# Whole fp32 weights on the two column halves of TensorE in place of split fp32r parts

## The edit

`RAW` becomes 8; `w_hi`, `w_lo` and both passes over the weights go, and `PLAIN` with them. All operands become whole fp32 and half as wide. For an "own" unit, block 0 is multiplied with its 64 stationary columns into output partitions 0 to 63 and block 1 into 64 to 127 of the same bank; the upper and lower half, now sums over different rows of the weights, are added where hi and lo were. "two" and "one" units have one product per block and accumulator in place of three. The columns of x, of mem and of pm are made by ACT and DVE in turn, a bank each, in place of hi by ACT and lo by DVE. The bias row of the gates is one fp32 product of 16 rows on the first half. SP waits for PE alone.

```diff
-RAW = 4
-SPLIT = 4
+RAW = 8
...
-        w_hi = place("w_hi", [P, SPLIT, UC], F32R)
-        w_lo = place("w_lo", [P, SPLIT, UC], F32R)
-        xs = place("xs", [P, KT, 2, CHUNK], F32R)
+        xs = place("xs", [P, KT, CHUNK])
...
                 if t >= RAW:
-                    sp.wait_ge(s_lo, splits(UNITS * (t - RAW + 1)))
-                    for unit in range(UNITS * (t - RAW), UNITS * (t - RAW + 1)):
-                        if plain[unit]:
-                            sp.wait_ge(s_mm, unit + 1)
+                    sp.wait_ge(s_mm, UNITS * (t - RAW + 1))
...
+                pe.wait_ge(s_raw[t % RAW], (t // RAW + 1) * 16)
+                w = [raw[:, t % RAW, n0 + k * GC:n0 + (k + 1) * GC] for k in range(HK)]
+                half = [slice(k * CHUNK, (k + 1) * CHUNK) for k in range(HK)]
+                first, final = i == 0, i == g.units - 1
+                if g.kind == "own":
+                    y = stationary.get(g.name, xs)
+                    for k in range(HK):
+                        last = pe.matmul(acc[half[k], g.banks[0], :], y[:, i * HK + k, :], w[k], start=first,
+                                         stop=final and not (g.gate and k == 0))
+                    if g.gate and final:
+
+                        row = int(g.name[4:]) * 4 + g.j
+                        one = ident[0:KT, row:row + 1].broadcast_to([KT, CHUNK])
+                        last = pe.matmul(acc[half[0], g.banks[0], :], one, bm_raw[:, :], start=False, stop=True)
+                elif g.kind == "heads":
+                    for n, b in enumerate(g.banks):
+                        for k in range(HK):
+                            last = pe.matmul(acc[half[k], b, 0:MHD], pm[:, i * HK + k, 2 * g.j + n, :],
+                                             w[k][:, n * MHD:(n + 1) * MHD], start=first, stop=final)
                 else:
...
+                            last = pe.matmul(acc[:, b, :], a, w[k], start=kt == 0, stop=kt == g.kts - 1)
...
-            def round_units(t):
-                act.wait_ge(s_raw[t % RAW], (t // RAW + 1) * 16)
...
+            def x_columns(r, bank):
+                act.wait_ge(*xn_pe.after(f"tr{r}", bank))
+                for kt in range(4 * bank, 4 * bank + 4):
+                    xn_act.inc(act.activation(x_of(r)[:, kt, :], side_flat[:, kt * P:(kt + 1) * P], ACT.Copy,
+                                              scale=prm[:, PC_G + kt:PC_G + kt + 1]), f"cols{r}")
...
-            def split_units(t):
-                for n in range(UNITS):
...
-                    dve.tensor_tensor(w_lo[:, k % SPLIT, :], raw[:, t % RAW, n * UC:(n + 1) * UC],
-                                      w_hi[:, k % SPLIT, :].bitcast(F32), ALU.subtract).then_inc(s_lo, 1)
```

More of the change, by code:

```diff
@@ L238, in hybrid_block @@
     TILES = len(units) // UNITS
-    plain = [g.kind in ("own", "heads") and any(u in range(*span) for span in PLAIN) for u, (g, i) in enumerate(units)]
-    split = [u for u in range(len(units)) if not plain[u]]
-    splits = lambda u: sum(not q for q in plain[:u])
     group = {(g.name, g.j): g for g in groups}
@@ L596, in products @@
                 t, n0 = unit // UNITS, unit % UNITS * UC
-                if plain[unit]:
-                    pe.wait_ge(s_raw[t % RAW], (t // RAW + 1) * 16)
-                else:
[L600 to L619, removed]
-                        for n, b in enumerate(g.banks):
[L621 to L625, removed]
-                            else:
[L627 to L636, removed]
-                            pe.matmul(o, a_hi, hi, start=first, stop=False)
-                            pe.matmul(o, a_hi, lo, start=False, stop=False)
-                            last = pe.matmul(o, a_lo, hi, start=False, stop=final)
@@ new lines, in products @@
+                pe.wait_ge(s_raw[t % RAW], (t // RAW + 1) * 16)
[16 more added lines that the diff above has]
+                                             w[k][:, n * MHD:(n + 1) * MHD], start=first, stop=final)
+                else:
+                    for k in range(HK):
+                        kt = i * HK + k
+                        for n, b in enumerate(g.banks):
+                            if g.name == "km":
+                                a = m_cols[:, kt, n * P:(n + 1) * P]
+                            else:
+                                a = x_cols[:, kt, :] if g.kind == "two" and n == 0 else x_cols_own[:, kt, :]
+                            last = pe.matmul(acc[:, b, :], a, w[k], start=kt == 0, stop=kt == g.kts - 1)
@@ L849, in _ @@
             columns_of_x(1)
-            pe.wait_ge(*xn_act.after("own"))
             pe.wait_ge(*xn_dve.after("own"))
@@ L863, in _ @@
         def _(act):
-            def round_units(t):
-                act.wait_ge(s_raw[t % RAW], (t // RAW + 1) * 16)
-                for n in range(UNITS):
-                    unit = UNITS * t + n
-                    if plain[unit]:
-                        continue
-                    k = splits(unit)
-                    if k >= SPLIT:
-                        act.wait_ge(s_mm, split[k - SPLIT] + 1)
-                    act.activation(w_hi[:, k % SPLIT, :], raw[:, t % RAW, n * UC:(n + 1) * UC], ACT.Copy).then_inc(s_hi, 1)
             def lo_half(g):
@@ L940, in steps @@
                     x_squares(0)
-                if X0_AT + 1 <= t <= X0_AT + WT:
-                    x_hi(0, [2 * (t - X0_AT - 1) + n for n in range(2)])
+                if t in (X0_AT + 1, X0_AT + 3):
+                    x_columns(0, t - X0_AT - 1)
                 if t == 2:
@@ L950, in steps @@
                     act.dma_start(bm_raw[:, :], b_merge).then_inc(s_bm, 16)
-                if MEM_TR + 2 <= t < MEM_TR + KT + 2:
+                if t - MEM_TR - 2 in range(KT) and (t - MEM_TR - 2) // 2 % 2 == 0:
                     kt = t - MEM_TR - 2
@@ L1119, in _ @@
             x_squares(1)
-            round_units(0)
             act.wait_ge(s_prm, 16)
-            x_hi(1)
-            act.wait_ge(*xn_act.after("hi1"))
-            xn_act.inc(act.activation(xs[:, :, 0, :], x_parts[:, 1, :, 0, CHUNK:P].bitcast(F32), ACT.Copy), "own")
-            round_units(1)
+            for b in (0, 2):
+                x_columns(1, b)
             for t in range(LAST):
-                if SPLIT // UNITS <= t < TILES:
-                    round_units(t)
                 for g in groups:
```

249 lines of the change are left out of this document (100 added, 149 removed).

## The program it belongs to

```python
xn = rmsnorm(x, norm_g); memn = rmsnorm(mem, mem_norm_g)
s_u, s_z, c_h, c_b, c_c, c_z, a_q, a_k, a_v, a_z, m_q, m_z = split(xn @ w_in)
y_ssm  = ssm_branch(s_u, ...) * silu(s_z)     # diagonal complex state space, gelu, gated w_glu
y_conv = conv_branch(c_h, c_b, c_c, conv_w) * silu(c_z)
y_att  = swa_branch(a_q, a_k, a_v, ...) * silu(a_z)   # window of two chunks of 64
y_mem  = mem_branch(m_q, memn, w_mem_kv, ...) * silu(m_z)
for b, y in enumerate((y_ssm, y_conv, y_att, y_mem)):
    merged += sigmoid(xn @ w_merge[b] + b_merge[b]) * (y @ w_branch[b])
return x + merged @ w_out
```

## Where the time went without the edit

| | |
|---|---|
| runs | 800.89, 801.46, 798.5 us; median 800.89 |
| span of the profiled execution, slowest core (0) | 799.3 us |
| spans of the other cores | 785.3 to 795.9 us |
| mean granted TensorE clock, core 0 | 0.942 |
| busy: PE, DVE, ACT, POOL | 658.2, 667.7, 524.3, 230.8 us |
| moved | 230.79 MB, mean 289 GB/s |
| last transfer waited for, end of the span | 790.2, 799.3 us |

### One profiled run, no edit

The page is one execution under the profiler, slowest core; times in us unless marked ns, Lnnn a source line. Parts: engine busy times, 40 slices in busy tenths (PEclk is TensorE's granted clock), DMA queues, the critical chain, the costliest instruction groups (busy, mean ns, idle before and its releaser), DMA issues.

```text
span 799.3 us, 8763 instructions; the slowest of 8 cores (785.3 to 799.3 us)
## 1 busy us (share of the span) xinstructions
PE 658.2 (82%) x2998; PEld 471.6 (59%) x2998; DVE 667.7 (84%) x690; ACT 524.3 (66%) x650; POOL 230.8 (29%) x200
## 2 busy tenths in 40 slices
PE   1578999699998999875898999877685985987886
PEld 1446877587766778763565667644353643654553
DVE  3798889477878888879978867898999699788896
ACT  3886887577677778664677778854253444587764
POOL 4560000003003030319118640498829204000000
PEclk9799999899999999987999999999698998899999
DMA  8999999999999999985798999977388598899995
GB/s 273 321 295 335 326 304 318 294 288 335 301 337 323 291 297 309 305 262 194 212 305 278 338 340 327 328 257 254 135 284 282 163 289 285 260 320 338 326 338 180
DMA packets 33868, 230.79 MB, mean 289 GB/s; under 512 B 3648, under 2 KB 5968, under 8 KB 6176
## 3 DMA queue, kind: packets, MB, share of 16 engines
q1 hardware_dynamic: 31120, 226.77, 86.8%
q10 hardware_dynamic: 2496, 1.86, 1.1%
q0 software_dynamic: 208, 1.60, 0.6%
HBM read 229.17 MB, written 1.05 MB: 288 GB/s over the span
## 4 chain that ended last, share of the span: by engine, by line
PE 27%; DMA 26%; DVE 18%; issue 11%; POOL 9%; ACT 8%; SPq 0%; DVEq 0%; ACTq 0%; POOLq 0%
DMA raw<-in_stream 21%; DVE w_lo L1149 12%; PE acc L612 6%; PE acc L613 5%; ACT w_hi L873 5%; PE acc L637 4%; PE acc L638 3%; PE acc L639 3%; DMA mem_rows<-in_mem 3%; DVE own_w L1406 2%; POOL own_z L1645 2%; PE side L724 2%; DMA raw<-in_w_out 1%; PE acc L609 1%; POOL hist L1604 1%
## 5 line engine op out<-in xcount | busy, mean ns | idle before, releaser
L1149 DVE TENSOR_TENSOR w_lo<-raw,w_hi 128x1024 fp32r<-128x1024 f32 x403 | 523.2, 1341 | 102.3 <-ACT w_hi L873 99.5
L873 ACT ACTIVATE w_hi<-raw 128x1024 fp32r<-128x1024 f32 x403 | 409.6, 1053 | 243.4 <-DMA raw<-in_stream 101.8
L612 PE MATMUL acc<-w_hi,xs 128*128 128x512 f32 x450 | 202.0, 449 | 56.3 <-DVE w_lo L1149 48.4
L613 PE MATMUL acc<-w_lo,xs 128*128 128x512 f32 x450 | 185.0, 411 | 0.0
L612 PEld LDWEIGHTS acc<-w_hi,xs 128*128 128x128 f32 x450 | 89.6, 199 | 105.6 <-DVE w_lo L1149 70.9
L613 PEld LDWEIGHTS acc<-w_lo,xs 128*128 128x128 f32 x450 | 89.9, 200 | 18.9 <-issue 3.1
L637 PE MATMUL acc<-w_hi,x_parts 128*128 128x512 f32 x144 | 60.3, 418 | 18.5 <-DVE w_lo L1149 16.1
L476 POOL TENSOR_SCALAR stat<-stat 128x2 f32<-128x2 f32 (+4 forms) x5 | 2.0, 391 | 248.8 <-ACT junk L991 125.3
L638 PE MATMUL acc<-w_lo,x_parts 128*128 128x512 f32 x144 | 58.4, 406 | 0.0
L639 PE MATMUL acc<-w_hi,x_parts 128*128 128x512 f32 x144 | 58.4, 405 | 0.0
L637 PEld LDWEIGHTS acc<-w_hi,x_parts 128*128 128x128 f32 x144 | 27.9, 194 | 30.9 <-DVE w_lo L1149 19.8
(11 more groups left out here) (333 smaller groups left out, 993.2 us busy)
## 6 DMA issues: line engine op xcount, KB each, us to landing
raw<-in_stream SPq DMA_DIRECT2D x204, 1024.0 KB, 8.1
raw<-in_w_out SPq DMA_DIRECT2D x8, 1024.0 KB, 8.6
x_rows<-in_x SPq DMA_DIRECT2D x2, 1024.0 KB, 8.8
mem_rows<-in_mem SPq DMA_DIRECT2D x1, 2048.0 KB, 27.5
bc<-in_ssm_bc POOLq DMA_DIRECT2D x1, 1536.0 KB, 13.0
line_dram<-line ACTq DMA_DIRECT2D x1, 768.0 KB, 20.3
bias<-line_dram ACTq DMA_DIRECT2D x2, 256.0 KB, 11.5
x_res<-in_x_own ACTq DMA_DIRECT2D x1, 256.0 KB, 8.8
```

What stands on the lines that cost most here:

```text
L612: pe.matmul(o, y, hi, start=first, stop=False)
L613: last = pe.matmul(o, y, lo, start=False, stop=final and not g.gate)
L873: act.activation(w_hi[:, k % SPLIT, :], raw[:, t % RAW, n * UC:(n + 1) * UC], ACT.Copy).then_inc(s_hi, 1)
L1149: dve.tensor_tensor(w_lo[:, k % SPLIT, :], raw[:, t % RAW, n * UC:(n + 1) * UC], w_hi[:, k % SPLIT, :].bitcast(F32), ALU.subtract).then_in ...
```

## On the chip

Change in run time: -9.0%.

The changed kernel takes 728.7 us (median of 4 runs, 728.4 to 729.2), the kernel before 799.7 on the same chip (4 runs, 797.5 to 801.5). The ratio is 0.910, with a 95% interval of 0.904 to 0.915. The forecast was 729, with a range of 702 to 778.

The account below looks back on a forecast made before the run. Transfers (693 us) and about 100 us of relay gaps bound the old kernel. Opening to 59, TensorE's 257 to 316, transfers' 394, 9 and 2 to 721, a tail to 727, plus 1.6: 729 us, range 702 to 778.

Parts of the forecast that it names:

- The halves overlap: On TensorE, the two products of an own or heads unit run side by side on the column halves: 0.86 us, not 1.72.
- Rival 1: On TensorE, halves not side by side or clock at its lower value: 1.72 us a unit, 934 us in all; chance 0.10.
- Its argument on the clock: Against the lower clock: PE would then be busy throughout, as in earlier stretches where the granted clock was 1.00.
- Change of shape: Changing TensorE's tile shape around wide units costs 0.1 us each, 6 us for 64; upper bound 0.39 each, 25 us.
- Opening: At the start, mem_rows lands at 43.9 us behind eight tiles; PE starts tile 8 at 51.5, tile 12 at about 59.
- Tiles 12 to 79: Stretch with the wide units, where TensorE is the bound: 257 us of its work, so tile 79 is done at 316.
- Tiles 80 to 211: Rest of the kernel, where transfers are the bound: 125 tiles at 3.15 us, 394 us, plus 9 and 2, ending at 721.
- some 0.3 of side work: In tiles 80 to 211, PE's side work per own tile, beside 1.72 us of products and 3.15 of transfer.
- The stop of the transfers in TensorE's stretch: In tiles 12 to 79, transfers would be 43 us ahead, the ring allows 25, so they stop some 18 us.
- SP waiting for PE hardly after tile 90: Sign expected in the new profile: the DMA queue's SP waits for PE in tiles 12 to 90 and hardly later.
- The GpSimd chain: At step 159, PE waits for POOL's path of 84 us against 72 of tiles: 12 us late, costed at nothing.
- What bound the kernel before: Two things: 231 MB at some 333 GB/s, 693 us, and about 100 us when the ACT-DVE-PE relay lets the queue run dry.

Follow-up runs that it names:

- the kernel on one half: Changed kernel with both blocks of a unit sent to the same column half, so nothing lies side by side: 872.3 us in one execution.
- the kernels with passes put back: Changed kernel, seven slots, scratch passes: both engines 811.1 us, DVE alone 799 to 806 (cores used), ACT alone 744.5, both with dependence 841.4.
- the by-unit kernel: Changed kernel with a whole unit (four records) on one column half and the next unit on the other: 743.9 us, ratio 0.928.

## Afterwards

### Why the prediction was right, and where its steps were not

The overlap of the halves and the order of the bounds came as forecast. That the time was met within 1 us is luck: several terms missed by 3 to 10 us and cancelled.

**The halves overlap, 0.86 us a unit: right.** 1.87 us a tile with the change of shape, and the kernel on one half shows what hung on it. The forecast took the value from L750 and L828, whose shapes were not this one; their ratio of 2 carried over.

**Rival 1 did not happen, and its price was too high.** The one-half kernel is that rival: 872 us, not 934. PE was busy 845.6 us there. An own unit is 3.58 / 2 = 1.79 us, 352 of them 630, wide and "one" 179, and so 37 is left for side work, folds, bias rows and shape changes, where the rival had 120; 25 us are idle. With 37 + 25 in place of 120 + 30 it decides from 1.6 us a unit, not 1.34. Its argument on the clock failed too: at 650 to 700 us PE is busy 35.76 of 50 us at a granted clock of 1.00.

**Change of shape, 0.1 us: too small, though far from the bound of 0.39.** The cycle of 5.50 us less 3.44 and 2 x 0.86 leaves 0.34 for two changes, 0.17 each. Over 64 changes that is 11 us in place of 6.

**Opening: nearly right.** ACT's first square began at 45.5 us (43.9 forecast), and PE went on at 52.5 (51.5); the timeline shows the chain as it was told:

```profile
45.53 1.91 ACT L882 ACTIVATE junk<-mem_rows 128x2048 f32<-128x2048 f32 x1 [24.69 <-DMA mem_rows<-in_mem]
...
52.51 1.12 PE L564 MATMUL acc<-raw,xs 128*64 128x512 f32 x2 [12.02 <-DVE cb L1105]
```

The first wide unit is at 61.9 us where 59 was forecast.

**Tiles 12 to 79, 257 us, done at 316: right as a sum.** They took 62 to 313.6, 252 us. PE had no wait in them, where 5 us were forecast, and the changes of shape round the wide units cost 5 more. Side work with its own changes of shape took what is left, some 14 us where the forecast had 19; the second of its two blocks of mem_rows mixing comes only after 313.6.

**Tiles 80 to 211: two errors that cancel.** The rate at full share was 336 to 345 GB/s, about 341, so a tile is 3.07 us, not 3.15: 125 tiles are 10 us shorter. But the transfers did not run freely from tile 80 on. L671 (the mixing of mem_rows) comes once a tile there:

```profile
308.29 1.89 PE L671 MATMUL side<-ma_pt,mem_rows 128*128 128x256 f32 x8
310.01 3.60 PE L584 MATMUL acc<-raw,x_cols_own 128*128 128x512 f32 x8
...
319.06 1.94 PE L564 MATMUL acc<-raw,xs 128*64 128x512 f32 x8
320.93 1.99 PE L671 MATMUL side<-ma_pt,mem_rows 128*128 128x256 f32 x8
322.85 1.94 PE L564 MATMUL acc<-raw,xs 128*64 128x512 f32 x8
```

One cycle is 322.85 - 319.06 = 3.8 us a tile against 3.07. The forecast's "some 0.3 of side work" was an average over the whole stretch, and six of the eight blocks stand in a row at its start. The share is 0.84 from 313.6 to 350 us, which is 5.8 us of transfers unused. Another 6 us go at the very end, where the share is 0.29 from 712.0 us until the last tile lands at 720.65. With both, 313.6 + 125 x 3.07 + 9 + 2 = 708.4 becomes 720.3, and the forecast had 721. The stop of the transfers in TensorE's stretch, forecast at 18 us, came to 28.

**The indicator "SP waiting for PE hardly after tile 90": wrong.** The wait view shows who releases the slot in a full ring, not that the queue is dry. Of the other indicators, PE was busy 633 us where some 600 stood, and from 150 to 200 us the share was 0.92 where it was to be below 0.9.

**The GpSimd chain, 12 us late at step 159: failed.** The durations were read where DVE's passes slowed POOL. Horner's rule and the b products took 28.2 us, not 45, in passes like the second of these rows; before they took 1.6 and more:

```profile
490.78 1.06 POOL L1473 TENSOR_TENSOR tmp<-hist,ssm_par 128x512 f32<-128x512 f32 x1 [43.06 <-ACT hist L1021]
491.91 1.05 POOL L1474 TENSOR_TENSOR tmp<-hist,ssm_par 128x512 f32<-128x512 f32 x1
...
550.62 2.35 POOL L1522 TENSOR_TENSOR own_z<-own_z,own_t 128x1024 f32<-128x1024 f32 x1
```

own_z was done at 553.0 us and its user (L776) came at 560.7; for the second half of the rows own_z was done at 602.3 and L776 came at 620.6. PE waited neither time. The step had been costed at nothing, so the sum did not suffer.

**What bound the kernel before: half right.** "Two things set the time", the transfers and the lost 100 us, stands. That in those 100 us "the relay lets the queue run dry" took the second cost for the first: in the kernels with passes put back DVE's load alone costs 70 to 75 us and the relay another 28. "No engine is full" was true of the span and wrong of the stretch: from 550 to 600 us have DVE busy 47.42 of 50 us at a share of 0.64. That DVE's load was the bound there in the kernel before as well is argued from these like rows; no run of that kernel without the load was made. The forecast of the time came out because the change removes load and dependence alike.

### What to carry to other kernels

When an engine is busy 47 of 50 us in the very stretch where the transfers stop, load is the first suspect, whatever its share of the span and whatever the waits name; a pass on scratch data put back on that engine alone tells load from dependence. When a 64-column stationary operand leaves half of TensorE's columns free, give the two blocks of a unit to the two halves: it halves the time of fp32 products. When the bound passes from one resource to another, take each side's cost tile by tile and not as a mean, and move work of the bound engine into its idle opening rather than shorten the idle time.

### What the runs showed of the hardware that was not expected

- Products for one column half start while four records for the other half stand ahead of them: 1.94 us for eight records in either order. Four records for one half with nothing for the other behind them take 1.86 us.
- POOL's elementwise passes take 1.6 times as long beside DVE passes with two inputs (1.27 and 2.03 us), in kernels that differ in DVE's load.
- The granted clock does not follow from PE's busy share alone: 1.00 at 35.76 of 50 us in the changed kernel, 0.83 at 36.72 before, and 0.81 with PE busy throughout in the by-unit kernel. The clock's cause stays open.
- All eight cores at once held 335 to 347 GB/s in stretches of 50 us at full share, above the 333 of the forecast; a core with four tiles queued in place of eight had 343 and 344.
